# Both modulation chunks of a pair multiplied in one step of the first layer's attention

## What was changed

Each odd step multiplies both chunks of its pair, one after the other; an even step multiplies none. Turning the pair, copying its rows and adding the bias stay in the steps where they were, and the number of matmuls is the same.

```diff
             def pe_step(self, e, n):
                 if n % 2 == 0 and n > 0:
                     self.pairs[n // 2 - 1].turn(e)
-                if n < 2 * len(self.pairs):
-                    self.pairs[n // 2].multiply(e, n % 2)
+                if n % 2 and n < 2 * len(self.pairs):
+                    for half in range(2):
+                        self.pairs[n // 2].multiply(e, half)
```

## The computation

```python
silu_c, silu_cc = jax.nn.silu(c), jax.nn.silu(c_ctx)
for l in range(DEPTH):                                   # DEPTH = 2
    mod_lat = silu_c @ w_ada[l] + b_ada[l]               # w_ada[l]: 1024 x 3072
    mod_ctx = silu_cc @ w_ada[l] + b_ada[l]
    x, ctx = _layer(x, ctx, mod_lat, mod_ctx, ...)

def _layer(...):
    sh, sc, gt = jnp.split(mod_lat, 3, axis=-1)
    xn = _rms_norm(x, g_norm) * (1 + sc[:, None]) + sh[:, None]
    ...
    s = jnp.einsum('bqkgd,bskd->bkgqs', q, k).astype(jnp.float32) * ATTN_SCALE
    p = jax.nn.softmax(s, axis=-1).astype(v.dtype)
    o = jnp.einsum('bkgqs,bskd->bqkgd', p, v)
    ...
    x = x + gt[:, None] * (y @ w_out)
```

## Baseline

| what | value |
|---|---|
| median of three runs | 1076.24 us (1076.22 to 1076.35) |
| span of the profiled execution | 1074.6 us |
| PE (TensorE) busy | 1066.0 us, 99% of the span |
| DVE (VectorE) busy | 721.0 us, 67% |
| ACT (ScalarE) busy | 575.9 us, 54% |
| granted TensorE clock, 190 to 270 us | 1.00 |
| DMA share, 210 to 260 us | 0.78 to 0.88 |

### One profiled run, no edit

How to read it: one execution, slowest core, us unless ns; L and a number is a source line. 1 busy time by engine, 2 the same in 40 slices (tenths; PEclk the granted TensorE clock), 3 DMA queues, 4 the chain that set the end, 5 groups by cost and what they waited for, 6 DMA issues and landing times.

```text
span 1074.6 us, 19953 instructions
## 1 busy us (share of the span) xinstructions
PE 1066.0 (99%) x8108; PEld 951.9 (89%) x8108; DVE 721.0 (67%) x1230; ACT 575.9 (54%) x977; POOL 141.7 (13%) x166
## 2 busy tenths in 40 slices
PE   9999999999999999999999999999999999999998
PEld 7887878656898999799999999999997899999997
DVE  4665566387554878768875676666776776766674
ACT  4532676544444467866665464444564555445454
POOL 0000010253200001532432000000023310000000
PEclk9999999999999999999999999999999999999999
DMA  9731121286613432057444365555533334555551
GB/s 382 318 137 67 73 79 40 98 287 213 229 40 119 146 138 80 9 189 235 148 167 157 121 233 174 180 196 168 204 139 118 119 119 157 197 199 177 212 177 40
DMA packets 25387, 168.79 MB, mean 157 GB/s; under 512 B 3280, under 2 KB 3536, under 8 KB 5456
## 3 DMA queue, kind: packets, MB, share of 16 engines
q1 hardware_dynamic: 25152, 167.25, 43.9%
q10 hardware_dynamic: 144, 0.26, 0.1%
HBM read 164.35 MB, written 1.05 MB: 154 GB/s over the span
## 4 chain that ended last, share of the span: by engine, by line
PE 96%; DVE 2%; ACT 2%; issue 0%; DVEq 0%; ACTq 0%
PE bank L437 26%; PE bank L438 25%; PE bank L439 25%; PE bank L1550 2%; PE bank L494 2%; PE bank L1714 2%; PE bank L1704 2%; PE bank L1694 1%; PE bank L1577 1%; PE bank L1568 1%; PE bank L446 1%; PE bank L2363 1%; PE bank L1395 1%; DVE wlo L415 1%; ACT TILE L1753 1%; PE bank L1688 1%
## 5 line engine op out<-in xcount | busy, mean ns | idle before, releaser
L437 PE MATMUL bank<-OPH,whi 128*128 128x256 f32 (+1 forms) x1716 | 519.7, 303 | 0.3
L439 PE MATMUL bank<-OPH,wlo 128*128 128x256 f32 (+1 forms) x1716 | 511.2, 298 | 0.0
L438 PE MATMUL bank<-OPL,whi 128*128 128x256 f32 (+1 forms) x1716 | 511.2, 298 | 0.0
L415 DVE TENSOR_TENSOR wlo<-raw,whi 128x1024 fp32r<-128x1024 f32 (+1 forms) x255 | 304.2, 1235 | 102.6 <-ACT whi L400 102.5
L437 PEld LDWEIGHTS bank<-OPH,whi 128*128 128x128 f32 x1716 | 328.0, 191 | 17.3 <-issue 5.2
L438 PEld LDWEIGHTS bank<-OPL,whi 128*128 128x128 f32 x1716 | 328.2, 191 | 10.0 <-issue 1.2
L439 PEld LDWEIGHTS bank<-OPH,wlo 128*128 128x128 f32 x1716 | 328.1, 191 | 9.8
L400 ACT ACTIVATE whi<-raw 128x1024 fp32r<-128x1024 f32 (+1 forms) x255 | 255.2, 1051 | 74.6 <-PE bank L439 72.1
L437 PE MATMUL bank<-whi,OPH 128*128 128x256 f32 (+2 forms) x272 | 93.8, 345 | 0.2 <-DVE OPL L717 0.2
L438 PE MATMUL bank<-wlo,OPH 128*128 128x256 f32 (+2 forms) x272 | 91.2, 335 | 0.0
L439 PE MATMUL bank<-whi,OPL 128*128 128x256 f32 (+2 forms) x272 | 91.1, 335 | 0.0
(11 more groups left out here) (291 smaller groups left out, 1136.6 us busy)
## 6 DMA issues: line engine op xcount, KB each, us to landing
raw<-in_stream SPq DMA_DIRECT2D x143, 1024.0 KB, 4.9
PROJ<-in_stream SPq DMA_DIRECT2D x5, 1024.0 KB, 18.8
raw<-in_stream SPq DMA_DIRECT2D x4, 1056.0 KB, 8.6
PROJ<-PROJ SPq DMA_DIRECT2D x32, 64.0 KB, 3.9
FIRST<-in_first SPq DMA_DIRECT2D x1, 1248.0 KB, 6.0
C<-in_con SPq DMA_DIRECT2D x1, 1157.5 KB, 7.3
FIRST<-in_first SPq DMA_DIRECT2D x1, 1024.0 KB, 8.1
WST<-in_w_s SPq DMA_DIRECT2D x2, 256.0 KB, 7.3
```

What stands on the lines that cost most here:

```text
L415: nc.vector.tensor_tensor(c.w[1][:, part], c.raw[:, part], c.w[0][:, part].bitcast(F32), ALU.subtract).then_inc(*raises(c.lo[h]))
L437: nc.tensor.matmul(out, w[0], x[0], start=start, stop=False, skip_group_check=skip)
L438: nc.tensor.matmul(out, w[0], x[1], start=False, stop=False, skip_group_check=skip)
L439: return nc.tensor.matmul(out, w[1], x[0], start=False, stop=stop, skip_group_check=skip)
```

## On the chip

The kernel needs nearly the same time, 0.13% more.

The kernel after took 1077.82 us (median of 21 runs, 1077.35 to 1078.39), the kernel before 1076.38 us in 21 runs taken with it. The ratio is 1.0013, with a 95% interval from 1.0008 to 1.0019: 1.44 us slower, a small loss that is clear of noise.

The account below looks back on a forecast made before the run. TensorE was taken as the bound, busy almost throughout in a fixed order. The terms -0.5 + 0.9 + 1.1 + 0.5 gave 2.0 us lost, so 1078.2 us, with a range from 1075.9 to 1080.8 us.

Parts of the forecast that it names:

- the loop of scores, maxima and exponentials: From one block's scores to the next block's; with 512 keys about 2.3 us after the scores, which even steps must cover.
- step 6: Maxima come late behind the copy of rows, which waits for the pair's second chunk; 1.1 us lost.
- Odd wide steps: Steps 5, 9, 13 with 512 keys: each waits some 0.2 us, which the second chunk covers; 0.5 us won.
- even wide steps: Steps 4, 8, 12: without the chunk 2.05 us of other work, about 0.3 us each exposed; 0.9 us lost.
- 0.5 us more for steps 2 and 14 to 16: Steps where the operand split and the loading of the next weights lie close; 0.5 us lost.
- The transfers should not bind: Three buffers still let two chunks land between two pairs, though two buffers now come free together; no time added.

## Afterwards

### Why the time came near the prediction, and its terms did not

The forecast was 1078.2 us, 2.0 us slower, and the kernel took 1077.82 us, 1.44 us slower. The direction came out and the size nearly, but most of the terms did not. The loss has two causes, both outside the loop of scores, maxima and exponentials that the forecast went by. The larger one is in step 3 (step j is the engines' work from the scores of block j to those of the next): without the chunk of step 2 ahead of it, TensorE reaches the turning of block 1 before GpSimd has normalised it, which makes steps 2 and 3 0.85 us longer. The other is in step 15: with both chunks of the seventh pair multiplied in step 13, two buffers come free 0.86 us apart in place of one in step 12 and one in step 13, their two transfers run side by side, and the second chunk of the last pair lands too late, which makes steps 14 and 15 0.55 us longer. With the pair of steps 2 and 3 and that of steps 12 and 13 put back into two steps each, and the other six left together, the kernel took 1076.26 us, against 1076.44 us for the kernel before.

That the sum came near is luck. It held 0.8 us too much for step 6 and 0.4 us too much for the steps with 512 keys, 0.9 us too little for the two places of the loss, and nothing for 0.2 us that steps 10 and 11 won; these errors nearly cancel.

Point by point:

- *TensorE bounds this stretch, and what counts is whether an even step still covers the loop from scores to scores.* The first half held. The second was too narrow: of the 1.40 us lost in the two places, the loop over maxima and exponentials is only a small part (a wait of 0.27 us at the scores of step 3). The cover that went from step 2 also hid GpSimd's normalising, and a chunk's place also sets when its buffer comes free.
- *Odd wide steps (those with 512 keys) win 0.5 us in all, even wide steps lose 0.9 us.* The waits moved as forecast: three of 0.23 to 0.26 us went, three of 0.36 to 0.38 us came. Both terms were somewhat small: three waits of "some 0.2 us" make 0.6 us and not 0.5 us, and the measured sums are 0.75 and 1.12 us. But the three pairs of steps came out 0.01 to 0.02 us shorter, not 0.4 us longer in all. The forecast priced a pair of chunks at 2 x 1.00 us; at a stretch they take 1.86 us, and that 0.14 us in each pair paid for the difference.
- *Step 6 loses 1.1 us, since VectorE's maxima come late behind a copy of rows that now waits longer.* This term was 0.8 us too large: a wait came, 0.67 us at the scores of step 7, but steps 6 and 7 lost only 0.31 us. The copy did come 0.98 us later, 0.68 us of it handed on from steps 2 and 3, but the maxima only 0.13 us. Between them stands VectorE's subtraction for the operand split, which took 1.53 us before, begun at 223.64 us while GpSimd worked from 222.58 to 224.62 us. After, it began at 224.63 us, when GpSimd (222.67 to 224.71 us) was done, and took 0.68 us. I read 1.53 us as the cost of the work. It took 0.68 us in the changed kernel and in all four of its variants, each time begun within 0.1 us of GpSimd's end, so I put the other 0.85 us down to contention with GpSimd, which the later copy avoids; no run tested that by itself. The Trainium skill, page "SBUF — State Buffer", section "Who interferes with whom", says that a VectorE instruction with two SBUF inputs contends with a GpSimd instruction that reads SBUF, and that the ports they share are an exclusive lock. The trace agrees: both operations here are of those kinds, and the subtraction took 1.53 us beside GpSimd and 0.68 us clear of it.
- *0.5 us more for steps 2 and 14 to 16, for the operand split and the loading of the next weights.* The places were nearly right (the waits stand in steps 3 and 15) and the term much too small: steps 2, 3, 14 and 15 lost 1.40 us, nearly the whole loss of 1.44 us. GpSimd, which carries most of it, wasn't named at all. With nothing moved but VectorE's inversion of block 1's sums to an earlier place, the changed kernel came down to 1076.98 us, and TensorE's wait for GpSimd in step 3 went from 0.61 us to zero; steps 2 and 3 took 6.97 us, against 7.80 us with the whole change and 6.95 us before.
- *The transfers should not bind, since three buffers let two chunks land between two pairs.* This missed at the last pair. One chunk of other weights stands between its two chunks in the stream, so its second chunk uses the buffer that step 13 gives back last, at 254.37 us. Another transfer, issued 0.86 us earlier, is still under way then, so it took 6.4 us to land, where it had taken 5.2 us before the change, and TensorE waited 0.55 us for it. With the pair of steps 12 and 13 alone put back into two steps, that wait was zero, steps 14 and 15 took 7.29 us in place of 7.98 us, and the kernel 1077.30 us. For the seven pairs ahead the argument held: the waits show no transfer there.

What is shown by time and what by the trace: the kernel with both places undone is told from the whole change by intervals that don't overlap (0.9989 to 1.0007, against 1.0008 to 1.0019). For each place alone the intervals touch, and the share of 0.85 and 0.55 us rests on the traces, where the other pairs of steps agree within 0.02 us over the changed kernel and the four runs, but for the growing of the transfer's wait.

### What to carry to other kernels

Work that is moved in an engine's fixed order is worth what it hid where it stood and what it released: list every wait that would end just behind it (here the turning's input from GpSimd), not only the loop that shows in the chain of waits, which names only those that bind already. When two buffers of a ring of three are given back at nearly the same time, count the transfers from the later release to the first use, other loads in the stream between included. And before a late instruction is shifted in a sum, compare its duration with the same instruction elsewhere in the trace; 1.53 us against 0.68 us was the sign that it was waiting inside.

### What the runs showed of the hardware

Two series of 8 matmuls of 256 columns (16 rows each in the trace), with 32-column weights in four column groups, took 1.86 us back to back, up to the start of the work behind them, against 1.00 us for each alone between other matmuls.

VectorE and GpSimd slowed each other inside their instructions, where no wait shows. VectorE's subtraction of 128 x 512 took 0.67 to 0.69 us clear of GpSimd. When it was begun while GpSimd multiplied, it took 0.84, 0.96, 1.47 and 1.53 us in four places. In step 2 GpSimd lost the time instead: the subtraction begun at 211.46 us took 0.68 us, and GpSimd's two multiplications of 128 x 512 around it 2.57 us, against 2.04 us in most places. By these figures some 0.53 us of TensorE's wait of 0.61 us in step 3 came from that collision; this is an estimate, and no run tested it.

The transfer of the last chunk (1 MB) landed 5.2 to 5.5 us after its issue in the kernels that issued the one ahead of it 3.7 us earlier, and 6.4 to 6.5 us after it where that one had been issued 0.86 us earlier.
